# Handing the hidden state over in two token parts, with the later tiles in pairs

## What was changed

The output-norm statistics and state tile 0 are made for tokens 0 to 127 first and then for the rest, in two PSUM banks; columns, roots, reciprocals and transposes have signals for each part. ScalarE takes both roots before it copies the last output tile, and the copies of all tiles carry the norm weights. VectorE scales Y in place instead of into TMP. State tiles 4 and 5, and 6 and 7, are renewed as pairs. ScalarE's second weight rounding comes after tile 0 of the state. The filler products are fewer. The last hand-over of the kernel stays as it was. Left out here: declarations of signals, the GpSimd wait that is renamed, and unchanged context.

```diff
 READS = 2 * HEADS
+
+
+X_GROUPS = [(0, 1), (1, 2), (2, 3), (3, 4), (4, 6), (6, 8)]
+X_GROUP_OF = [g for g, (first, end) in enumerate(X_GROUPS) for m in range(first, end)]
 
...
         Y_ROWS, X_ROWS = PS[:, 7, 0:TP], PS[:, 6, 0:TP]
+        A_COL, B_COLS = PS[:, 6, 300:301], PS[:, 7, 400:400 + TT - 1]
+        ROWS_AB = PS[:, 6:8, :].rearrange("p b n -> p (b n)")[:, 512 - P:512 - P + TP]
         (BETA, G, GC, EG, NEG_EG, KTS, EL, NK, CK, WQ, RO, T0, T1, T2, T3, T4) = (TOK[:, i, :, :] for i in range(16))
...
                 else:
-                    act.wait_ge(x_new.sem, x_new.at((j - 1) * KT + m, layer))
+                    before = (layer, j - 1) if j > 0 else (layer - 1, 2)
+                    if m == 0:
+                        act.wait_ge(x_new_a.sem, x_new_a.at(before[1], before[0]))
+                        act.activation(XH[:, m, 0:P], X[:, m, 0:P], ACT.Copy,
+                                       scale=gain(layer, j, 0, m)).then_inc(x_hi_a.sem, 1)
+                        act.wait_ge(x_new.sem, x_new.at(before[1] * len(X_GROUPS), before[0]))
+                        act.activation(XH[:, m, P:T], X[:, m, P:T], ACT.Copy, scale=gain(layer, j, 0, m)).then_inc(x_hi.sem, 1)
+                        return
+                    act.wait_ge(x_new.sem, x_new.at(before[1] * len(X_GROUPS) + X_GROUP_OF[m], before[0]))
                 act.activation(XH[:, m, 0:T], X[:, m, :], ACT.Copy, scale=gain(layer, j, 0, m)).then_inc(x_hi.sem, 1)
...
 
-            def prenorm(layer, j):
+            def prenorm(layer, j, second):
 
...
                     x_high(layer, j, m)
+                    if m == 0:
+                        split_high(*second, 1)
+                        continue
+                    if m == 1:
+                        x_square(layer, j, 0)
                     if m < 4 or j == 1:
...
                     act.wait_ge(y_acc.sem, acc_value)
-                act.activation(SQY[b][:, 0:n], ps[:, 0:n], ACT.Square).then_inc(y_sq.sem, 1)
-                scale = gain(layer, j, 1, m) if (layer, j) == (DEPTH - 1, 2) else 1.0
-                act.activation(hidden(Y, m, n), ps[:, 0:n], ACT.Copy, scale=scale).then_inc(y_copied.sem, 1)
+                split = m == KT - 1 and (layer, j) != (DEPTH - 1, 2)
+                if split:
+                    act.activation(SQY[b][:, 0:P], ps[:, 0:P], ACT.Square).then_inc(y_sq_a.sem, 1)
+                    act.activation(SQY[b][:, P:n], ps[:, P:n], ACT.Square).then_inc(y_sq.sem, 1)
+                    act.wait_ge(y_cols_a.sem, y_cols_a.at(j, layer))
+                    act.activation(RC[:, 0, 0:1], A_COL, ACT.Sqrt, bias=EPSC[:, 0:1], scale=1.0 / D_MODEL).then_inc(y_root_a.sem, 1)
+                    act.wait_ge(y_cols.sem, y_cols.at(j, layer))
+                    act.activation(RC[:, 0, 1:], B_COLS, ACT.Sqrt, bias=EPSC[:, 0:1], scale=1.0 / D_MODEL).then_inc(y_root.sem, 1)
+                else:
+                    act.activation(SQY[b][:, 0:n], ps[:, 0:n], ACT.Square).then_inc(y_sq.sem, 1)
+                act.activation(hidden(Y, m, n), ps[:, 0:n], ACT.Copy, scale=gain(layer, j, 1, m)).then_inc(y_copied.sem, 1)
 
...
                 second = ahead(layer, LAST_CHUNK[j], 2)
+                nxt = (layer, j + 1) if j < 2 else (layer + 1, 0)
+                if nxt[0] < DEPTH:
+                    prenorm(*nxt, second)
+                    return
                 act.wait_ge(y_cols.sem, y_cols.at(j, layer))
                 act.activation(RC[:, 0, :], Y_COLS, ACT.Sqrt, bias=EPSC[:, 0:1], scale=1.0 / D_MODEL).then_inc(y_root.sem, 1)
-                split_high(*second, 1)
-
-                nxt = (layer, j + 1) if j < 2 else (layer + 1, 0)
-                if nxt[0] < DEPTH:
-                    prenorm(*nxt)
 
...
                 split_low(*second, 0)
-                dve.wait_ge(y_root.sem, y_root.at(j, layer))
-                dve.reciprocal(RC[:, 1, :], RC[:, 0, :]).then_inc(y_inv.sem, 1)
-                dve.wait_ge(y_rows.sem, y_rows.at(j, layer))
-
-                def scaled(m):
-
-                    if m >= 2:
-                        dve.wait_ge(x_new.sem, x_new.at(j * KT + m - 2, layer))
-                    dve.scalar_tensor_tensor(TMP[m % 2][:, 0:n], Y[:, m, 0:n], gain(layer, j, 1, m), Y_ROWS[:, 0:n],
-                                             ALU.mult, ALU.mult).then_inc(y_scaled.sem, 1)
-
-                def add(m):
-
-                    dve.wait_ge(y_scaled.sem, y_scaled.at(j * KT + m, layer))
-                    dve.tensor_tensor(X[:, m, 0:n], X[:, m, 0:n], TMP[m % 2][:, 0:n], ALU.add).then_inc(x_new.sem, 1)
+
+                def scaled(g, cols, signal):
+
+                    first, end = X_GROUPS[g]
+                    row = ROWS_AB[:, cols].unsqueeze(1).to_broadcast([P, end - first, cols.stop - cols.start])
+                    dve.wait_ge(y_copied.sem, y_copied.at(j * KT + end - 1, layer))
+                    dve.tensor_tensor(Y[:, first:end, cols], Y[:, first:end, cols], row, ALU.mult).then_inc(signal.sem, 1)
+
+                def add(g, cols, scaled_by, value, signal):
+
+                    first, end = X_GROUPS[g]
+                    dve.wait_ge(scaled_by.sem, value)
+                    dve.tensor_tensor(X[:, first:end, cols], X[:, first:end, cols], Y[:, first:end, cols],
+                                      ALU.add).then_inc(signal.sem, 1)
 
                 if nxt[0] == DEPTH:
+                    dve.wait_ge(y_root.sem, y_root.at(j, layer))
+                    dve.reciprocal(RC[:, 1, :], RC[:, 0, :]).then_inc(y_inv.sem, 1)
+                    dve.wait_ge(y_rows.sem, y_rows.at(j, layer))
                     for g in range(KT // 2):
...
                     return
-                scaled(0)
-                add(0)
-                for m in range(KT):
-                    if m + 1 < KT:
-                        scaled(m + 1)
-                    if nxt[0] < DEPTH:
+                def scaled_group(g):
+                    scaled(g, slice(0, n), y_scaled)
+
+                def add_group(g):
+                    add(g, slice(0, n), y_scaled, y_scaled.at(j * len(X_GROUPS) + g, layer), x_new)
+
+                dve.wait_ge(y_root_a.sem, y_root_a.at(j, layer))
+                dve.reciprocal(RC[:, 1, 0:1], RC[:, 0, 0:1]).then_inc(y_inv_a.sem, 1)
+                dve.wait_ge(y_rows_a.sem, y_rows_a.at(j, layer))
+                scaled(0, slice(0, P), y_scaled_a)
+                dve.wait_ge(y_root.sem, y_root.at(j, layer))
+                dve.reciprocal(RC[:, 1, 1:], RC[:, 0, 1:]).then_inc(y_inv.sem, 1)
+                add(0, slice(0, P), y_scaled_a, y_scaled_a.at(j, layer), x_new_a)
+                dve.wait_ge(y_rows.sem, y_rows.at(j, layer))
+                scaled(0, slice(P, n), y_scaled)
+                add(0, slice(P, n), y_scaled, y_scaled.at(j * len(X_GROUPS), layer), x_new)
+                for g, (first, end) in enumerate(X_GROUPS):
+                    if g + 1 < len(X_GROUPS):
+                        scaled_group(g + 1)
+                    for m in range(first, end):
                         prenorm(*nxt, m)
-                    if m == 2:
+                    if g == 2:
                         split_low(*second, 1)
-                    if m + 1 < KT:
-                        add(m + 1)
+                    if g + 1 < len(X_GROUPS):
+                        add_group(g + 1)
                 if nxt[0] < DEPTH:
...
 
+                def first_part(*tiles):
+
+                    handed = j - 1 + 3 * layer
+                    for cols, ready, value in ((slice(0, P), x_hi_a, handed), (slice(P, n), x_hi, j * KT + 3 * KT * layer)):
+                        pe.wait_ge(ready.sem, ready.at(value))
+                        for slot, half in tiles:
+                            out, (wh, wl) = PS[:, 2 * slot + half, cols], block_of(layer, at + slot, half * KT)
+                            pe.matmul(out, wh, XH[:, 0, cols], start=(cols.start == 0), stop=False)
+                            pe.matmul(out, wl, XH[:, 0, cols], start=False, stop=False)
+                    pe.wait_ge(x_lo.sem, x_lo.at(j * KT, layer))
+                    for slot, half in tiles:
+                        pe.matmul(PS[:, 2 * slot + half, 0:n], block_of(layer, at + slot, half * KT)[0], XL[:, 0, 0:n],
+                                  start=False, stop=False)
+
                 gate, up, gate2, up2 = (0, 0), (0, 1), (1, 0), (1, 1)
...
                 split(layer, at + 1, 0)
-                for kt in range(2):
+                first_part(gate, up, gate2)
+                for kt in range(1, 3):
                     part(kt, gate, up, gate2)
-                part(2, gate, up, gate2)
                 split(layer, at + 1, 1)
...
                 for _ in range(n):
-                    pe.matmul(PS[:, 6, 0:P], mask("ident"), mask("ident"), start=True, stop=True)
+                    pe.matmul(PS[:, 4, 0:P], mask("ident"), mask("ident"), start=True, stop=True)
+
+            def out_norm_ab(layer, j):
+
```

(37 more changed lines are left out.)

## The program it belongs to

```python
def rms_norm(x, gain):
    y = x * lax.rsqrt(jnp.mean(x * x, axis=-1, keepdims=True) + NORM_EPS)
    return y * gain

def swiglu(x, w_gate, w_up, w_down):
    return (jax.nn.silu(x @ w_gate) * (x @ w_up)) @ w_down

for l in range(DEPTH):
    ng = norm_gains[l]
    x = x + 0.5 * rms_norm(swiglu(rms_norm(x, ng[0]), ffn1_gate[l], ffn1_up[l], ffn1_down[l]), ng[1])
    mix, s, cg, cs = mixer(rms_norm(x, ng[2]), ...)
    x = x + rms_norm(mix, ng[3])
    x = x + 0.5 * rms_norm(swiglu(rms_norm(x, ng[4]), ffn2_gate[l], ffn2_up[l], ffn2_down[l]), ng[5])
```

## Where the time went without the edit

| what | value |
|---|---|
| median of 3 runs | 1414.47 us |
| span of the profiled execution | 1412.4 us |
| PE busy | 1391.3 us (99%) |
| DVE busy | 862.0 us (61%) |
| ACT busy | 629.7 us (45%) |
| share of the chain that ended last: PE, DVE, ACT | 95%, 3%, 1% |

### Its profile

One profiled execution on the slowest core, in us unless ns is written; L12 is line 12 of the kernel. 1 busy time (PEld: TensorE's weight loads), 2 busy tenths in 40 slices (PEclk: granted clock), 3 DMA queues, 4 the chain that ended last, 5 costly groups with the idle time before them and its releaser, 6 DMA issues.

```text
span 1412.4 us, 25251 instructions
## 1 busy us (share of the span) xinstructions
PE 1391.3 (99%) x10788; PEld 1369.1 (97%) x10788; DVE 862.0 (61%) x1510; ACT 629.7 (45%) x1002; POOL 32.4 (2%) x130
## 2 busy tenths in 40 slices
PE   9999999999999999999999999999999999999997
PEld 8999999898999999999999999998999999999997
DVE  5655533787697765553376555337886968655433
ACT  5443333582644544433354333335826345444331
POOL 0000000110000000000000000001100000000000
PEclk9999999999999999999999999999999999999998
DMA  6544344422216334434435443444221263444342
GB/s 220 208 149 149 121 143 141 132 90 87 71 61 217 118 130 142 149 122 144 155 121 207 150 149 117 140 142 140 90 93 65 90 214 122 150 149 149 123 144 99
DMA packets 49760, 190.93 MB, mean 135 GB/s; under 512 B 6160, under 2 KB 8720, under 8 KB 49136
## 3 DMA queue, kind: packets, MB, share of 16 engines
q1 hardware_dynamic: 49040, 184.19, 38.9%
q0 software_dynamic: 608, 5.12, 0.9%
HBM read 182.86 MB, written 6.43 MB: 134 GB/s over the span
## 4 chain that ended last, share of the span: by engine, by line
PE 95%; DVE 3%; ACT 1%; issue 0%; DMA 0%; SPq 0%
PE PS L1493 27%; PE PS L1494 27%; PE PS L1495 27%; PE PS L1533 2%; PE PS L1664 2%; PE PS L1538 2%; PE PS L1534 2%; DVE WL L1040 1%; PE PS L1813 1%; PE PS L1662 1%; PE PS L1705 1%; ACT XH L751 1%; DVE XL L1052 1%; PE PS L1769 1%; PE PS L1788 1%; DVE X L1104 0%
## 5 line engine op out<-in xcount | busy, mean ns | idle before, releaser
L1493 PE MATMUL PS<-XH,WH 128*128 128x336 f32 (+1 forms) x1728 | 550.6, 319 | 0.0
L1495 PE MATMUL PS<-XH,WL 128*128 128x336 f32 (+1 forms) x1728 | 543.2, 314 | 0.0
L1494 PE MATMUL PS<-XL,WH 128*128 128x336 f32 (+1 forms) x1728 | 542.8, 314 | 0.0
L1040 DVE TENSOR_TENSOR WL<-RAW,WH 128x1024 fp32r<-128x1024 f32 (+1 forms) x312 | 398.8, 1302 | 193.3 <-ACT WH L734 192.8
L734 ACT ACTIVATE WH<-RAW 128x1024 fp32r<-128x1024 f32 (+1 forms) x312 | 343.1, 1118 | 222.0 <-DMA RAW<-in_w_down 173.3
L1493 PEld LDWEIGHTS PS<-XH,WH 128*128 128x128 f32 x1728 | 325.4, 188 | 1.4 <-issue 0.4
L1494 PEld LDWEIGHTS PS<-XL,WH 128*128 128x128 f32 x1728 | 325.5, 188 | 0.3
L1495 PEld LDWEIGHTS PS<-XH,WL 128*128 128x128 f32 x1728 | 325.2, 188 | 0.0
L1493 PE MATMUL PS<-HH,WH 128*128 128x336 f32 (+1 forms) x704 | 221.4, 314 | 0.0
L1494 PE MATMUL PS<-HL,WH 128*128 128x336 f32 (+1 forms) x704 | 221.3, 314 | 0.0
L1495 PE MATMUL PS<-HH,WL 128*128 128x336 f32 (+1 forms) x704 | 221.2, 314 | 0.0
(11 more groups left out here) (252 smaller groups left out, 1220.7 us busy)
## 6 DMA issues: line engine op xcount, KB each, us to landing
RAW<-in_w_up SPq DMA_DIRECT2D x176, 512.0 KB, 4.3
RAW<-in_w_down SPq DMA_DIRECT2D x64, 704.0 KB, 4.1
RAW<-in_w_in SPq DMA_DIRECT2D x56, 512.0 KB, 4.3
RAW<-in_w_out SPq DMA_DIRECT2D x16, 512.0 KB, 4.2
SEQ_S<-in_states SPq DMA_DIRECT2D x2, 2048.0 KB, 9.7
out_state_s<-SEQ_S POOLq DMA_DIRECT2D x2, 2048.0 KB, 8.9
X<-in_x SPq DMA_DIRECT2D x8, 168.0 KB, 4.8
out_y<-X SPq DMA_DIRECT2D x4, 320.0 KB, 2.3
```

The lines of the kernel that those rows point to most:

```text
L1040: dve.tensor_tensor(WL[slot][:, cols], RAW[slot][:, cols], WH[slot][:, cols].bitcast(F32), ALU.subtract).then_inc(split_lo.sem, 1)
L1493: pe.matmul(out, wh, xh, start=first, stop=False)
L1494: pe.matmul(out, wh, xl, start=False, stop=False)
L1495: return pe.matmul(out, wl, xh, start=False, stop=last)
```

## Measured

The edit hardly moved the run time (+0.42%).

The changed kernel takes 1419.58 us (median of 7 runs, 1415.25 to 1423.98) against 1414.47 us in as many runs of the kernel before: 1.0042 times, 95% interval 1.0028 to 1.0057 (the quotient of the two medians is 1.0036). It is slower by about 0.4%. The profiled execution was the slowest of the seven.

What follows compares the result with a forecast made beforehand. Only about 4.5 us at each of five hand-overs, some 23 of 1414 us, could move. With 2 x 0.6 us lost and 2 x 0.6 + 0.8 won (-0.8 us), it predicted 1414.0 us, range 1409 to 1421.

Steps and rivals of the forecast that it cites:

- The lateness: After a first FFN: reciprocal near 257.2 us instead of 256.19, behind W8X and the weights; about 0.6 us lost, twice.
- The credit: After a first FFN: what the split saves after the reciprocal, set against its delay, leaving about 0.6 us lost.
- the likeliest case: Whole kernel: no measurable change, -0.8 us, 1414.0 us predicted; chance of same 0.45.
- the strongest way to slower: After a first FFN: some 2 us idle halves TensorE's clock, half-pace products at several hand-overs, about 1421 us; slower 0.28.
- the sum: All five hand-overs: 2 x 0.6 us lost, 2 x 0.6 + 0.8 won, giving -0.8 us.
- The other three hand-overs: After mixers and the second FFN: tile 1 about 0.4 us earlier, each about 0.6 won, plus 0.2 from later pairs.
- the pairs: Later state tiles renewed two at a time: save VectorE a little, perhaps 0.2 us at the end of each entry.

## Review

### Why the prediction of no change was wrong

**The main cause.** ScalarE's new order, which takes both roots before it copies the last output tile, pushes W8X, the rounded copy of a small weight block that only the mixer reads, to after all three at the two hand-overs that follow a first FFN. VectorE does W8X and 1.22 us of weight subtraction ahead of the reciprocal, so the reciprocal comes 3.7 us after the first column sums instead of 2.4. Two prices follow. The chain is longer, and TensorE, with one filler where four stood, idles 2.15 us; its granted clock then is 0.50 from about 259.1 to 265.9 us and again in layer 1, over the next sub-layer's first products. With W8X made early and all else of the change kept, the kernel took 1410.80 us against 1419.58: the whole loss goes, and a gain of 0.27% over the kernel before is left. With only the idle filled by eight more fillers, it took 1415.57 us: some 4 us of the 8.8 are the clock's, the other 4.8 are lateness (2.4 and 2.3 us by the two stages, that is, the time from a hand-over's first column sums to those of the next sub-layer's norm).

**The lateness was seen, and its size was half of the truth.** The forecast had the reciprocal of layer 0 at 257.2 us; it came at 257.56. Of about 1.0 us of lateness it took 0.6 us as loss per hand-over, crediting the two-part chain with the rest. With the clock kept whole by fillers the two stages took 22.45 and 22.38 us against 21.23 and 21.25, so 1.2 and 1.1 us each, 2.3 us in all. The late order alone, put into the kernel before, cost 2.6 us. The credit had no ground here. After the mixer of layer 0 the split makes the reciprocal start 1.28 us after the column sums instead of 1.86, but from there to the rounding of tile 1, which sets the pace, it takes 3.81 us instead of 3.59, since VectorE has two scalings and two additions for tile 0 first. After a first FFN the weights on VectorE decide when the reciprocal starts, so the gain ahead of it is gone, and the loss behind it stays (3.79 us with nine fillers against 3.60).

**The step that failed is the choice of the likeliest case.** The fall of the clock was written down only as the strongest way to slower, with 1421 us; the likeliest case kept the clock whole, and the sum was -0.8 us. So the fall stood at nothing in the sum, and it cost 4.0 us: the changed kernel took 1419.58 us, and 1415.57 with the idle filled, where the clock stayed whole in both entries. The evidence was there. In the profile before, the clock had fallen at the kernel's end after nothing but column sums and a 0.56 us wait (it was 0.50 from about 1402.5 us on):

```profile
1402.37 0.84 PE L1511 MATMUL PS<-MK,RC 128*128 128x128 f32 x3 [0.56 <-DVE RC L1091]
```

The estimate of the change's own hand-over held a 2 us idle with little work before it. A named risk that the rows already show in like conditions belongs into the sum: with 4.0 us for the clock, 2.3 for the lateness and 0.6 won elsewhere it comes to 5.7 us, against 5.1 measured. That 1419.58 us lies near the 1421 us of that way to slower is in part luck: it had the clock falling at several hand-overs, which happened at two, and the lateness made up for most of the difference. The Trainium skill, page "TensorE: Matmul & The Clock Gate", section "HAM oscillation — how this bites in real kernels", tells of a kernel whose products start at half clock again after each wait for a transfer. This trace agrees as far as products after a wait go, with 0.50 over the 26 recorded from 259.36 to 265.50 us; the waits of that kernel are longer, and by the measurement a wait of 2.15 us for VectorE was enough here.

**The other three hand-overs went as forecast up to tile 1, and less came of it.** After the mixer of layer 0 the first product came 3.06 us after the column sums instead of 4.53. But tile 1 of the rounded state came at 5.09 us instead of 5.45, 0.36 us earlier (0.4 was forecast), and the stage ended 0.1 us earlier, 0.3 and 0.15 at the two others: 0.6 us in all where 2.0 were counted. Part went to the pairs, credited with 0.2 us per entry. In that entry VectorE adds tiles 6 and 7 in one step, and TensorE waits for tile 6; rows of the changed kernel:

```profile
479.00 0.85 DVE L1131 TENSOR_TENSOR X<-X,Y 128x672 f32<-128x672 f32 x1
479.89 1.04 ACT L768 ACTIVATE XH<-X,PAR_ALL 128x336 fp32r<-128x336 f32 x2 [0.45 <-DVE X L1131]
...
480.52 0.42 PE L1578 MATMUL PS<-XH,WH 128*128 128x336 f32 x1 [0.18 <-ACT XH L768]
```

And of the kernel before, the rounding of tile 6:

```profile
476.19 0.58 ACT L751 ACTIVATE XH<-X,PAR_ALL 128x336 fp32r<-128x336 f32 x1
```

Rounding of tile 6 starts 14.91 us after the column sums (479.89, sums at 464.98), against 14.75 in the kernel before (476.19, sums at 461.44): tile 1 was 0.36 us early, tile 6 is 0.16 us late, since a pair is handed over only when both are added. Tile 7 gains by its pair: it is rounded 15.95 us after the column sums instead of 16.96. So TensorE's last wait in the entry moves from tile 7 to tile 6, behind which more products stand: 7.9 us from there to the norm's column sums, against 6.6. That the pairs took the 0.3 us is argued from these rows; no run undid them.

**What stays open.** Between the hand-overs the clock also falls in the mixers, in the profiled executions not at all (W8X early) to five times (the changed kernel), and not always at the same instructions (the products after 296.5 us of the changed kernel ran at half clock, the same ones after 293.4 us of the kernel before at full). Falls go with much of the runs' spread: of the 35 runs of the kernel before, the ten with a mean granted clock of 0.991 or 0.992 took 1415.90 to 1417.29 us, the seven with 0.996 or 0.997 took 1410.94 to 1412.87. Falls in the mixers may also be the 0.9 us that filling the idle gave beyond the two entries' 3.1, which was not measured apart. Whether a fall in the entry brings on those in the mixer was not settled.

### What to carry to other kernels

When work is put earlier in an engine's queue, list what it pushes back in that queue, and follow each of those to the engine that takes it in order: here a 0.25 us copy on ScalarE that nobody needed at once held up what stood ahead of a reciprocal in VectorE's queue, and moving it out was worth 8.8 us. Look for such work and move it out of the hand-over instead of ordering within it. And when fillers are cut because a wait has become shorter, read the wait at every place the code runs: at three hand-overs four fillers were enough, at the two with another order before them they were not.

### What the runs showed that was not expected

The clock fell with shorter waits than I had thought needed: after 0.81 us with four fillers (TensorE busy for 3.75 of the 5.20 us up to the entry), and within a wait of 1.42 us with the fillers of the kernel before in one layer, but not with 1.37 us in the other. It stayed whole with a wait of 0.35 us behind nine fillers. What it costs depends on what it meets. In the changed kernel it slowed the entry's products, 1.5 to 1.6 us per entry; with the late order alone it came before the transposes, slowed these and the fillers, and was over when the entry began; the stage of that layer was only 0.4 us longer than that of the layer without a fall. With few fillers in the kernel before, the clock also fell in the mixer of layer 0, from about 379.5 to 383 us, at no cost to be seen: that mixer took 183.0 us, as it did with W8X early, where the clock stayed whole. The same page of the Trainium skill, section "What's actually happening", says of a kernel's start that the number of products at half clock differs from run to run of the same kernel. The runs here show the like for whole executions: the mean granted clock of the kernel before lay between 0.991 and 0.997 in 35 runs.
